# Layer norms by token tile, residual from the transposed x and routing by ranks in a four-layer encoder trunk

### What does this kernel compute?

```python
def layer_norm(x, g, b):
    xf = x.astype(jnp.float32)
    mu = jnp.mean(xf, axis=-1, keepdims=True)
    xc = xf - mu
    var = jnp.mean(xc * xc, axis=-1, keepdims=True)
    return (xc * lax.rsqrt(var + LN_EPS) * g + b).astype(x.dtype)

def moe_ffn(x, router_w, router_bias, w_gate, w_up, w_down):
    ...
    scores = jax.nn.sigmoid((t @ router_w).astype(f32))
    sel = scores + router_bias.astype(f32)
    grp = sel.reshape(-1, MOE_N_GROUPS, MOE_EXPERTS_PER_GROUP)
    grp_score = jnp.sum(lax.top_k(grp, MOE_TOP_K)[0], axis=-1)
    best = jnp.argmax(grp_score, axis=-1)
    in_group = (jnp.arange(MOE_N_EXPERTS) // MOE_EXPERTS_PER_GROUP)[None, :] == best[:, None]
    _, idx = lax.top_k(jnp.where(in_group, sel, -jnp.inf), MOE_TOP_K)
    ...
    for e in range(MOE_N_EXPERTS):
        h = jax.nn.silu(t @ w_gate[e]) * (t @ w_up[e])
        y = y + gates[:, e:e + 1] * (h @ w_down[e])

def reference(x, ...):
    for i in range(DEPTH):
        ...
        x = layer_norm(ALPHA * x + mix, ln_mix_g[i], ln_mix_b[i])
        ffn = moe_ffn(x, router_w, router_bias, moe_w_gate[i], moe_w_up[i], moe_w_down[i])
        x = layer_norm(ALPHA * x + ffn, ln_ffn_g[i], ln_ffn_b[i])
    return x
```

### What does the change do?

- The norm keeps its statistics on VectorE, but is scaled in one pass, x times 1/sigma minus mu/sigma, on ScalarE (and VectorE for the last half of the second tile). It takes the token tiles one after the other; `project_out` and the last `combine` finish the first tile first and signal it.
- Gain and offset of the norm are applied where x has been transposed, as a scale and bias for each partition (`ln_t`), in `xt_evac`, which ScalarE and VectorE share by banks, and in the evacuation of the gathered rows (`fill`). For the next mixer's residual VectorE applies them to x itself in four steps under the projections (`x_step`).
- The residual of the experts is a product of the transposed x with ALPHA times the identity, in 16 products of 128 columns instead of 4 of 512.
- The experts are chosen by ranks (how many values beat this one), in fewer steps; the slots of the first window are formed ahead of the loop, those of the next inside it.
- The first two weight tiles of the next mixer are split before the norm that ends the experts. Router and projection wait bank by bank. The output is stored by token tile.
- Tiles in SBUF are laid out anew, so that these buffers do not overlap the experts' ring.

The core of the diff (long removed blocks, which stand above, are left out):

```diff
...
+X_BANKS = ((0, 2), (1, 3), (4, 6), (5, 7))
+K_ORDER = [k for pair in X_BANKS for k in pair]
...
-    sp.wait_ge(S["ln_done"], 2 * DEPTH * TT)
-    sp.dma_start(out.rearrange("(a p) d -> p a d", p=P), x[:]).then_inc(S["store"], 16)
-    sp.wait_ge(S["store"], 16)
+    for tt in range(TT):
+        sp.wait_ge(S["ln_done"], tt + 1)
+        sp.dma_start(out[tt * P:tt * P + P, :], x[:, tt, :]).then_inc(S["store"], 16)
+    sp.wait_ge(S["store"], 16 * TT)
...
     def turn_x(n):
         for tt in range(TT):
-            if n == 0:
+            if n > 0:
+                pe.wait_ge(S["xn_a"], TT * (n - 1) + tt + 1)
+            elif tt == 0:
                 pe.wait_ge(S["x_in"], 16)
...
+                pe.wait_ge(S["consts"], 10)
+            for bank, pair in enumerate(X_BANKS):
+                if n > 0 and tt == 1 and bank == 2:
+                    pe.wait_ge(S["xn_v"], n)
+                for i, k in enumerate(pair):
+                    t = pe.transpose(x_bank(n, bank)[:, i * T + tt * P:i * T + tt * P + P], x[:, tt, k * P:k * P + P], ident[:])
+                if tt == TT - 1:
                     t.then_inc(S["xt_ps"], 1)
...
-            for k in range(KT):
+            for i, k in enumerate(K_ORDER):
+                if n == 0 and c == 0 and i % 2 == 0:
+                    pe.wait_ge(S["xt_lo"], 4 * L + i // 2 + 1)
                 for m, (w, part) in enumerate(((tile_hi, 0), (tile_lo, 0), (tile_hi, 1))):
                     t = pe.matmul(ps[pg % 4][:, c * T:c * T + T], w[:, c, k * P:k * P + P], xt_parts[:, part, k, :],
-                                  start=k == 0 and m == 0, stop=k == KT - 1 and m == 2)
+                                  start=i == 0 and m == 0, stop=i == KT - 1 and m == 2)
             t.then_inc(S["tile_used"], 1)
     def project_out(L, n_ct, ready):
-        for ct in range(n_ct):
-            ready(ct, 0)
+        def part(ct, tt):
+            tok = slice(tt * P, tt * P + P)
+            for half in range(2):
+                c = slice(half * 512, half * 512 + 512)
+                ready(ct, 2 * tt + half)
+                for n, (part, w) in enumerate(((0, tile_hi), (0, tile_lo), (1, tile_hi))):
+                    t = pe.matmul(ps[4 + 2 * tt + half][:, :], lhs_parts[:, ct % LB, part, tok], w[:, ct % 2, c],
+                                  start=ct == 0 and n == 0, stop=ct == n_ct - 1 and n == 2)
+            return t
+        def operands(ct):
             pe.wait_ge(S["lhs_lo"], lhs0(L) + ct + 1)
             pe.wait_ge(S["tile_lo"], out0(L) + ct + 1)
...
+        for ct in range(n_ct - 2):
+            operands(ct)
+            part(ct, 0)
+            part(ct, 1).then_inc(S["tile_used"], 1)
+        last = (n_ct - 2, n_ct - 1)
+        for ct in last:
+            operands(ct)
+            t = part(ct, 0)
+        t.then_inc(S["o_tt0"], 1)
+        for ct in last:
+            part(ct, 1).then_inc(S["tile_used"], 1)
...
     def moe(L, g):
-        xt_wait(2 * L + 1)
         if L == 0:
             pe.wait_ge(S["rt_in"], 16 * 3)
-        for tt in range(TT):
-            for k in range(KT):
+        for i, k in enumerate(K_ORDER):
+            if i % 2 == 0:
+                xt_wait(2 * L + 1, i // 2)
+            for tt in range(TT):
                 t = pe.matmul(ps[4][:, tt * NE:tt * NE + NE], xT[:, k, tt * P:tt * P + P], w_rt[:, k, :],
-                              start=k == 0, stop=k == KT - 1)
+                              start=i == 0 and tt == 0, stop=i == KT - 1 and tt == TT - 1, skip_group_check=True)
         t.then_inc(S["rt_ps"], 1)
         if L == 0:
             pe.wait_ge(S["zeroed"], 12)
...
+        for tt in (1, 0):
+            if tt == 0:
+                pe.wait_ge(S["rt_exp"], L + 1)
+            for k in range(KT):
+                pe.matmul(ps[4 + 2 * tt + k // 4][:, (k % 4) * P:(k % 4) * P + P], xT[:, k, tt * P:tt * P + P], alpha_i[:, :],
+                          start=k % 4 == 0, stop=False, skip_group_check=True)
...
-            pe.wait_ge(S["fill_sb"], gw * (4 * NQ) + (4 * (p // 2) + 4))
...
+                    if k % 2 == 0:
+                        pe.wait_ge(S["fill_sb"], gw * (4 * NQ) + (4 * (p // 2) + k // 2 + 1))
...
-            gate_values(gw)
+            pe.wait_ge(S["disp_sb"], gw * 2 + (2 * L + 2))
             for p in range(NP):
                 q, a0 = p // 2 + 1, 2 * (p % 2)
                 gate_up(gw, p)
                 if p == 0:
+                    gate_values(gw)
...
     def xt_evac(n):
...
+        for bank, pair in enumerate(X_BANKS):
+            if bank % 2 == 0:
+                act.wait_ge(S["xt_ps"], 4 * n + bank + 1)
+                for i, k in enumerate(pair):
+                    src = x_bank(n, bank)[:, i * T:i * T + T]
+                    if n == 0:
+                        ins = act.activation(xT[:, k, :], src, ACT.Copy)
+                    else:
+                        ins = act.activation(xT[:, k, :], src, ACT.Identity,
+                                             scale=ln_t[:, n - 1, 0, k:k + 1], bias=ln_t[:, n - 1, 1, k:k + 1])
+                ins.then_inc(S["xt_a"], 1)
             if n % 2 == 0:
-                act.activation(xt_parts[:, 0, 2 * kp:2 * kp + 2, :], x_t, ACT.Copy).then_inc(S["xt_hi"], 1)
+                act.wait_ge(S[("xt_a", "xt_v")[bank % 2]], 2 * n + bank // 2 + 1)
+                both = slice(pair[0], pair[1] + 1, 2)
+                act.activation(xt_parts[:, 0, both, :], xT[:, both, :], ACT.Copy).then_inc(S["xt_hi"], 1)
...
     def norm(n):
+        if n == 0:
+            act.wait_ge(S["lnt_in"], 16)
         for tt in range(TT):
             act.wait_ge(S["ln_stats"], TT * n + tt + 1)
-            act.activation(rs[:, tt:tt + 1], mv[:, tt, 1:2], ACT.Sqrt).then_inc(S["ln_root"], 1)
+            act.activation(rs[:, tt:tt + 1], mv[:, tt, 1:2], ACT.Sqrt, bias=eps_t[:, 0:1]).then_inc(S["ln_root"], 1)
+            if n == 2 * DEPTH - 1:
+                continue
+            act.wait_ge(S["ln_rs"], TT * n + tt + 1)
+            for half in range(TT - tt):
+                c = slice(half * 512, half * 512 + 512)
+                src = x[:, tt, c] if n % 2 == 0 else ps[4 + 2 * tt + half][:, :]
+                ins = act.activation(x[:, tt, c], src, ACT.Identity, scale=rs[:, tt:tt + 1], bias=nmr[:, tt:tt + 1])
+            ins.then_inc(S["xn_a"], 1)
+        if n % 2 == 0:
+            act.activation(warm[:, n:n + 1], rs[:, 0:1], ACT.Exp)
...
-        act.activation(x_hi[:, :, :], x[:, :, :], ACT.Copy).then_inc(S["xhi_sb"], 1)
+        act.wait_ge(S["xn_a"], TT * (2 * L + 1))
+        for tt in range(TT):
+            if tt == 1:
+                act.wait_ge(S["xn_v"], 2 * L + 1)
+            act.activation(x_hi[:, tt, :], x[:, tt, :], ACT.Copy).then_inc(S["xhi_sb"], 1)
...
-            act.activation(xg[:, q % 2, 2 * kp:2 * kp + 2, :].rearrange("p k c -> p (k c)"),
-                           ps[kp if q == 0 else 3][:, :], ACT.Copy).then_inc(S["fill_sb"], 1)
+            for k in (2 * kp, 2 * kp + 1):
+                ins = act.activation(xg[:, q % 2, k, :], ps[kp if q == 0 else 3][:, (k % 2) * T:(k % 2) * T + T], ACT.Identity,
+                                     scale=ln_t[:, 2 * L, 0, k:k + 1], bias=ln_t[:, 2 * L, 1, k:k + 1])
+            ins.then_inc(S["fill_sb"], 1)
...
+        if L < DEPTH - 1:
+            tile_high(L + 1, 0)
+            tile_high(L + 1, 1)
...
+    def residue(n, bank):
+        dve.wait_ge(S["xt_hi"], 2 * n + bank + 1)
+        both = slice(X_BANKS[bank][0], X_BANKS[bank][1] + 1, 2)
+        dve.tensor_tensor(xt_parts[:, 1, both, :], xT[:, both, :], xt_parts[:, 0, both, :].bitcast(F32), ALU.subtract)\
+            .then_inc(S["xt_lo"], 1)
+    def xt_evac(n):
+        for bank, pair in enumerate(X_BANKS):
+            if bank % 2 == 1:
+                dve.wait_ge(S["xt_ps"], 4 * n + bank + 1)
+                for i, k in enumerate(pair):
+                    src = x_bank(n, bank)[:, i * T:i * T + T]
+                    if n == 0:
+                        ins = dve.tensor_copy(xT[:, k, :], src)
+                    else:
+                        ins = dve.tensor_scalar(xT[:, k, :], src, ln_t[:, n - 1, 0, k:k + 1], ln_t[:, n - 1, 1, k:k + 1], ALU.mult, ALU.add)
+                ins.then_inc(S["xt_v"], 1)
+            if n % 2 == 0 and bank > 0:
+                residue(n, bank - 1)
+        if n % 2 == 0:
+            residue(n, 3)
+    def x_step(L, i):
+        n = 2 * L - 1
+        if i == 0:
+            dve.wait_ge(S["lngb_in"], 32 * L)
+        tt, part = i % 2, i // 2
+        if part == 1:
+            dve.wait_ge(S["x_new"], 4 * (L - 1) + tt + 1)
+        dve.tensor_tensor(x[:, tt, :], x[:, tt, :], ln_gb[:, part, :], (ALU.mult, ALU.add)[part]).then_inc(S["x_new"], 1)
...
-    def norm(n):
+    def norm(n, g):
+        L, mixer = n // 2, n % 2 == 0
         if n == 0:
             dve.wait_ge(S["x_in"], 16)
+            dve.wait_ge(S["lnt_in"], 16)
+        def source(tt, half):
```

(141 more changed lines are left out.)

192 lines of the change are left out of this document (52 added, 140 removed).

### What does the profiler show before the change?

The page is one execution under the profiler, slowest core; times in us unless marked ns, Lnnn a source line. Parts: engine busy times, 40 slices in busy tenths (PEclk is TensorE's granted clock), DMA queues, the critical chain, the costliest instruction groups (busy, mean ns, idle before and its releaser), DMA issues.

```text
span 1504.7 us, 18404 instructions
## 1 busy us (share of the span) xinstructions
PE 1306.3 (87%) x7072; PEld 918.1 (61%) x7072; DVE 659.8 (44%) x1295; ACT 517.4 (34%) x962; POOL 82.4 (5%) x164
## 2 busy tenths in 40 slices
PE   6999778799968886999598887999799986979995
PEld 6999556554466454544397456554399974755542
DVE  3885657411154436111441435311369765663113
ACT  3554543222134332221242333222255555432211
POOL 2000610000010000000000000000000025000000
PEclk9999879699978567999799557899989998978998
DMA  7445104499922007699472117499534430174991
GB/s 282 165 162 177 43 28 156 208 367 424 382 90 79 1 32 303 260 416 427 120 216 95 39 50 299 161 425 421 220 126 167 171 139 0 54 306 164 416 426 60
DMA packets 48330, 303.77 MB, mean 202 GB/s; under 512 B 6850, under 2 KB 10114, under 8 KB 13170
## 3 DMA queue, kind: packets, MB, share of 16 engines
q1 hardware_dynamic: 44848, 291.00, 49.3%
q0 software_dynamic: 3104, 11.14, 2.8%
q10 hardware_dynamic: 290, 0.44, 0.1%
HBM read 299.94 MB, written 2.62 MB: 201 GB/s over the span
## 4 chain that ended last, share of the span: by engine, by line
PE 80%; DVE 11%; ACT 5%; issue 3%; DMA 1%; POOL 0%; DVEq 0%; ACTq 0%; POOLq 0%
PE ps L405 20%; PE ps L669 15%; PE ps L423 8%; PE ps L696 8%; PE ps L652 5%; PE ps L706 4%; PE ps L562 2%; PE ps L598 2%; PE ps L618 2%; PE ps L581 2%; PE ps L512 1%; PE ps L580 1%; DVE x L1102 1%; PE ps L525 1%; PE ps L627 1%
## 5 line engine op out<-in xcount | busy, mean ns | idle before, releaser
L405 PE MATMUL ps<-xt_parts,tile_hi 128*128 128x256 f32 x1696 | 315.7, 287 | 17.8 <-DVE tile_lo L1057 17.5
L405 PEld LDWEIGHTS ps<-xt_parts,tile_hi 128*128 128x128 f32 x1696 | 269.9, 194 | 20.4 <-issue 14.9
L1057 DVE TENSOR_TENSOR tile_lo<-ring,tile_hi 128x1024 fp32r<-128x1024 f32 x154 | 188.2, 1224 | 166.4 <-ACT tile_hi L797 165.3
L797 ACT ACTIVATE tile_hi<-ring 128x1024 fp32r<-128x1024 f32 x154 | 163.1, 1063 | 246.8 <-PE ps L405 172.9
L405 PE MATMUL ps<-xt_parts,tile_lo 128*128 128x256 f32 x848 | 241.7, 285 | 0.0
L669 PE MATMUL ps<-ring,xg 128*64 128x512 f32 x1024 | 225.4, 592 | 0.0
L405 PEld LDWEIGHTS ps<-xt_parts,tile_lo 128*128 128x128 f32 x848 | 164.7, 194 | 0.0
L669 PEld LDWEIGHTS ps<-ring,xg 128*64 128x64 f32 x1024 | 73.3, 137 | 143.8 <-issue 143.8
L423 PE MATMUL ps<-tile_hi,lhs_parts 128*128 128x512 f32 x384 | 129.4, 415 | 9.0 <-DVE arena L1202 3.5
L1401 DVE TENSOR_TENSOR y_lo<-ps,y_hi 128x512 fp32r<-128x512 f32 x64 | 44.2, 691 | 202.8 <-ACT y_hi L999 202.8
L696 PE MATMUL ps<-ring,hT 128*64 128x512 f32 x512 | 116.9, 598 | 3.8 <-ACT hT L994 3.8
(11 more groups left out here) (233 smaller groups left out, 1754.2 us busy)
## 6 DMA issues: line engine op xcount, KB each, us to landing
ring<-in_moe_w SPq DMA_DIRECT2D x192, 1024.0 KB, 9.0
ring<-in_ssd_w_in SPq DMA_DIRECT2D x40, 1024.0 KB, 5.0
ring<-in_ssd_w_out SPq DMA_DIRECT2D x16, 1024.0 KB, 4.9
ring<-in_ca_w_in SPq DMA_DIRECT2D x12, 1024.0 KB, 9.7
ring<-in_swa_w_in SPq DMA_DIRECT2D x6, 1024.0 KB, 11.8
ring<-in_swa_w_out SPq DMA_DIRECT2D x4, 1024.0 KB, 4.9
ring<-in_ca_w_out SPq DMA_DIRECT2D x4, 1024.0 KB, 4.8
ln_gb<-in_ln_mix_g POOLq DMA_DIRECT2D x4, 512.0 KB, 4.2
```

Source lines behind the costliest of these rows:

```text
L405: t = pe.matmul(ps[pg % 4][:, c * T:c * T + T], w[:, c, k * P:k * P + P], xt_parts[:, part, k, :], start=k == 0 and m == 0, stop=k == KT - ...
L797: act.activation(hi, w, ACT.Copy).then_inc(S["tile_hi"], 1)
L1057: dve.tensor_tensor(lo, w, hi.bitcast(F32), ALU.subtract).then_inc(S["tile_lo"], 1)
```

### How long did it take before?

| | us |
|---|---|
| time before, median of 3 (lowest, highest) | 1504.19 (1502.75, 1504.51) |
| the profiled execution's own time | 1506.65 |
| its span | 1504.7 |
| PE busy | 1306.3 (87%) |
| DVE busy | 659.8 (44%) |
| ACT busy | 517.4 (34%) |
| granted clock, mean | 0.87 |
| chain of waits | PE 80%, DVE 11%, ACT 5%, issue 3%, DMA 1% |

### What was expected?

TensorE's chain, 80% of the chain of waits, was taken as the bound; 32 us after mixers, 24 after experts and 2 at the end make 58 of 1504 us, about 1446; forecast 1447 us, range 1428 to 1472.

### Faster or slower?

Change in run time: -4.4%.

| | before | after |
|---|---|---|
| time, median of 4 (lowest, highest), us | 1503.77 (1502.75, 1504.51) | 1437.31 (1435.92, 1440.37) |
| ratio after to before | | 0.9561, 95% interval 0.9543 to 0.9579 |
| span of the profiled execution, us | 1504.7 | 1434.2 |

What follows compares the result with a forecast made beforehand.

Steps and rivals of the forecast that it cites:

- After the mixer the norm shrinks from 10.9 to 5.5 us: Norm between a mixer's last product and transposing: begun under the last matmuls, scaled on ScalarE beside VectorE, 5.5 of 10.9 us left.
- Evacuation on two engines and the router bank by bank save 1.5 us: Transposing and evacuating ahead of the router, after each mixer: about 1.5 us of 2.85 removed.
- The residual in short products gains little: Experts' residual as 32 short products instead of 8 long: 6.29 us before, about 6.5 to 7 after, partly started earlier.
- Count and slots save 1.3 us each time: Before the experts' first gather: the shorter count and earlier slots save about 1.3 us.
- 8 us after each mixer, 32 in all: From a mixer's end to the experts' first gather, 31.0 us in layer 0: some 8 us saved, four times, 32 us.
- 8 us after each of three expert stages, 24 in all: From the experts' end to the next projection, 16.0 us in layer 0: 8 us saved, three times, 24 us.
- Nothing at the start: Kernel start to the first projection: the prediction's sum held no term for it.
- The end and the split store, 2 us: End of the kernel: the last norm and the split store give about 2 us.
- The way to the other side, the experts' weights set the pace: Expert weights pace four stages, returning the gain; waits and split evacuations cost 2 us at seven boundaries: 1512 us; slower 0.04.
- Added gains and early slots hide: VectorE's added gain steps and early slots should hide under the projections, costing nothing.
- The rival by the clock: TensorE's shorter pauses keep its granted clock up, giving a good part of the gain; posed with the follow-ups, no chance given.

### Why the time fell by 66 us, and where the forecast was short

The main cause is the norm's place between two stages: a chain of dependent steps in which TensorE stands still, eight times in the kernel. With the norm of before put back as a whole (after the last product, all on VectorE, in two passes) and all else kept as changed, the kernel took 1469.85 us, 32.5 of the 66.5 us. With the entry of the next stage as before (wait for all four banks, first weight tiles split late) it took 1456.81 us, 19.5 us. Together that is 52 us. The other 14 us were not undone as one. Stage by stage the traces of the kernel before and the changed one differ by 4.5 us from the end of the counts to the gather (shorter count, slots formed ahead), 1.9 us from the router to the residual, which no longer waits for the exponential, and 6.4 us in the gather, which ran at the full clock more often; 2.1 us are lost again behind the gather. The choice by ranks adds little: with the former choice put back the kernel took 2.5 us more, within the scatter of the runs, and the traces show some 0.6 us of it on the chain.

Of the norm's 32.5 us, starting under the last products is worth 10.6 us (1447.88 without it). That is a balance: without the early start the stretches around the norms were 17.3 us longer, but in the four mixers the wait for the last weight tile, 4.7 us, was gone. ScalarE beside VectorE is worth 6.4 us at most (1443.66 with VectorE alone); the trace of that kernel has 4.3 us at the norms, and 2.3 us at the start, where nothing was edited. By difference, and only so, about 15 us are left to the single pass, with gain and offset at the transposed banks, and to the token tiles taken one after the other; no run parts these two.

Point by point:

- *After the mixer the norm shrinks from 10.9 to 5.5 us.* Right: the second tile's transposes began 10.97 us behind the last product before and 5.2 after (259.01 against 253.83). The forecast credited the engines working side by side in part; with VectorE alone these transposes began 0.8 us later, and the router no more than 0.15 us, since the table load of the next point then lay off the chain.
- *Evacuation on two engines and the router bank by bank save 1.5 us.* Wrong in size: from the second tile's transposes to the router it was 2.85 us before (269.47 to 272.32) and 2.5 after (259.01 to 261.53). The change has ScalarE compute a small exponential right behind its scaling, so the table load of 1.28 us and that exponential of 0.20 us lie on the chain in front of the first evacuation, and part of them delays it. Where the load ran earlier, with the norm of before put back or with VectorE scaling alone, the same stretch took 1.8 and 1.9 us, so the load's place costs 0.6 to 0.7 us in layer 0. Before, the load ran while the router's products did and held up nothing, as the timeline of the kernel before has it:

```profile
274.07 1.28 ACT L964 ACT_TABLE_LOAD   x1
```

- *The residual in short products gains little.* Right: with long products put back the kernel took 0.4 us more, which is nothing. (The trace has two records for each of these products in float32, 32 and 8, for the 16 and 4 of the code.)
- *Count and slots save 1.3 us each time.* Nearly right: from the end of the counts to the gather 3.1 us before (286.46 to 289.56) and 2.0 after in layer 0, and 1.1 us less in the mean of the four layers.
- *8 us after each mixer, 32 in all.* Right up to the gather: 31.06, 30.64, 30.90 and 30.78 us from the last product before, 22.81, 23.09, 22.64 and 21.65 after, a gain of 33.2 us. Behind that point another 4.3 us came that the sum did not hold, from the gather to the first combine: the gather itself went from 6.6, 5.6, 6.8 and 6.7 us to 4.1, 5.6, 5.5 and 4.1, which is 6.4 us, and what follows it gave 2.1 back.
- *8 us after each of three expert stages, 24 in all.* The mechanism held, the term was mis-sized: it measured 28.3 us. The sum took layer 0's 16.0 us for all three, and the other two were 18.8 and 21.4, the last with the products for dt (the step sizes of the state-space mixer, a small product ahead of its projection) behind the full evacuation.
- *Nothing at the start.* A missed term: the first projection comes at 18.55 instead of 23.9 us, 5.4 us. The products for dt now run bank by bank under the evacuation instead of behind it. Not all of it is sure: these same products took 3.7 us in the changed kernel's trace, but 6.7 us in two other kernels with the same start, whose first projection came at 20.9 and 21.0 us. Against these two 2.9 us are left; why the products were slower there was not settled.
- *The end and the split store, 2 us.* Right: 1.8.
- *The way to the other side, the experts' weights set the pace.* Did not happen: from the first to the last combine each expert stage takes 95.3 us before and after, to 0.1 us, in layer 0 at 391 and 392 GB/s. The gain is carried through every stage between. (Some 2 us at each of seven boundaries would also make 1518 us, and not 1512.)
- *Added gains and early slots hide.* Right as far as can be seen. The four mixers took 780.7 us before and 783.2 after; in six kernels with parts of the change undone, five of them with the same added steps, they took 778 to 785 us, so no cost of the steps can be told from this. Another cost can: finishing the first token tile first makes TensorE wait 1.1 to 1.2 us in each mixer for the remainder of the last weight tile, and its idle time ahead of the output projection's products is 13.6 or 13.7 us in every kernel with that order and 9.0 us in the three without it. The forecast put this at nothing; it is 4.7 us.

So the forecast's 58 us became 70.5 us between the two profiled executions (66.5 between the medians): 5.4 us at the start, 4.3 at the experts' exits, 4.3 behind the gather and 1.2 ahead of it came on top, and the mixers took 2.5 more. What was wrong is the sum over the boundaries, with a start and a wait in the mixers left out and the evacuation's saving taken as 1.5 us where it was 0.3, and not the main mechanism. That the total came so near is in part luck, since these misses have both signs. The measured 1437.3 us lies 10 us below the forecast of 1447 and within its range of 1428 to 1472.

The rival by the clock falls as the main cause. TensorE's granted clock averaged 0.87 of full speed before and 0.89 after, and the pauses are shorter now, so the gain could have been the clock's. Making the pause after the mixer 2.7 us longer cost 2.7 us at the router and left the gather at 4.1 to 5.5 us; with the whole norm of before, and TensorE idle for 8.4 us again ahead of the first transposes, the gather still took 4.1 to 5.6 us, and all stages outside the pauses were 1 us shorter together, or 3.7 us longer if the wait for the last weight tile, which that kernel lacks, is left aside. The clock's part is seen in the gather, and the experiments do not tie it to the norm.

### What carries over to other kernels?

Where one engine does the bulk and others a chain between its stages, look at the start of each piece of the chain and not at its engine's busy time: here VectorE and ScalarE are busy for longer than before and the kernel is 4.4% faster. Begin the chain under the last products by finishing one half of the result first, move per-column factors behind the transpose, where they are a scale per partition and cost no pass, and let the next stage wait for parts. Look at what each of these asks for sooner: finishing one half first cost 1.2 us of waiting for a weight tile in each mixer here, and a table load placed by hand came to lie on the chain. Before counting a gain several times, read every boundary of its kind: two of three here were 3 to 5 us longer than the one that the sum was made from.

### What did the runs show of the hardware?

The pass over 512 elements in float32 by VectorE with a multiply and an add takes 543 ns from SBUF and 805 ns from PSUM. The Trainium skill, VectorE: DVE Perf Modes, section "Why PSUM operands drop a tier", says that the faster mode for such an operation needs both read ports of SBUF and is lost with a PSUM operand; the two numbers agree. ScalarE takes 808 and 774 ns for the same.

Every table load of ScalarE took 1283 ns, 34 of them in either kernel. The Trainium skill, ScalarE: Activation LUTs, section "What ACT_TABLE_LOAD costs", gives about 1283 ns for the load, which agrees, and about 1380 ns of drain beside it. In the changed kernel's trace the exponential starts 0.01 us behind the load's end (260.26 to 260.27) and the load 0.02 us behind the scaling, so no such drain is on this chain, and the measurement decides.

The granted clock at the gather is not the same from layer to layer. Windows of the kernel before, over the end of the counts, the pause and the gather of layer 0 (us; PE, PEld, DVE, ACT, POOL busy; granted clock):

```profile
285.20:286.40 1.20, 1.20 (x7) 0.71 (x5) 1.03 (x6) 0.00 (x0) 0.00 (x0) 1.00 0.00 0
286.40:289.50 3.10, 0.05 (x1) 0.00 (x0) 1.74 (x10) 0.88 (x1) 0.00 (x0) 0.82 0.00 0
289.50:296.10 6.60, 6.54 (x34) 6.55 (x35) 1.85 (x3) 2.19 (x4) 0.00 (x0) 0.57 0.01 2
```

The same in the changed kernel, and the gather of its layer 1:

```profile
273.40:274.60 1.20, 1.20 (x12) 1.11 (x10) 0.07 (x1) 0.00 (x0) 0.00 (x0) 1.00 0.03 14
274.60:276.60 2.00, 0.00 (x1) 0.00 (x0) 1.79 (x7) 0.15 (x1) 0.00 (x0) 1.00 0.00 0
276.60:280.60 4.00, 3.96 (x32) 3.89 (x32) 1.66 (x4) 3.85 (x7) 0.00 (x0) 1.00 0.02 4
...
572.50:578.10 5.60, 5.51 (x32) 5.39 (x32) 1.92 (x4) 4.09 (x7) 0.00 (x0) 0.70 0.00 0
```

In layer 0 of the kernel before the clock fell from 2.4 to 1.2 GHz in the 3.1 us pause behind the counts, and the gather's products took 6.6 us; in the changed kernel the pause is 2.0 us, the clock stays up from the counts through the gather in layers 0 and 3 (4.1 us) and falls to 1.2 GHz for part of the gather in layers 1 and 2 (5.6 and 5.5 us). Why it holds in some layers and not in others was not settled. What would hold it always was not tried.
